# Loading the experts' down matrices from a second engine's queue

**Profile.** The page is one execution under the profiler, slowest core; times in us unless marked ns, Lnnn a source line. Parts: engine busy times, 40 slices in busy tenths (PEclk is TensorE's granted clock), DMA queues, the critical chain, the costliest instruction groups (busy, mean ns, idle before and its releaser), DMA issues.

```text
span 1964.1 us, 22504 instructions
## 1 busy us (share of the span) xinstructions
PE 1570.3 (80%) x9750; PEld 882.6 (45%) x9750; DVE 566.5 (29%) x1110; ACT 283.9 (14%) x607; POOL 45.8 (2%) x24
## 2 busy tenths in 40 slices
PE   9999999876666576569899999999757566666776
PEld 6687688432222232223365877885223222222322
DVE  3654782211111121123335446612211112111211
ACT  3233210210000000001122432102000000000010
POOL 0300000000000000000003000000000000000000
PEclk9999999998888788789999999999888778887889
DMA  8522055699999999999972224276999999999998
GB/s 299 229 93 86 1 206 238 258 384 434 432 432 431 432 432 432 430 428 436 424 306 86 101 113 174 116 306 271 437 433 428 435 429 431 432 436 431 431 419 362
DMA packets 27660, 643.86 MB, mean 328 GB/s; under 512 B 2992, under 2 KB 4528, under 8 KB 7088
## 3 DMA queue, kind: packets, MB, share of 16 engines
q1 hardware_dynamic: 26384, 638.41, 77.0%
q10 hardware_dynamic: 1184, 4.07, 0.6%
HBM read 641.42 MB, written 1.05 MB: 327 GB/s over the span
## 4 chain that ended last, share of the span: by engine, by line
PE 50%; DMA 47%; DVE 2%; issue 1%; DVEq 1%; ACT 0%; SPq 0%; ACTq 0%
DMA region<-w_down_dram 42%; PE ps L1016 11%; PE ps L616 7%; PE ps L679 6%; PE ps L786 6%; PE ps L852 3%; PE ps L951 2%; DMA consts<-consts_dram 2%; DMA ring<-w_gbu_dram 2%; PE ps L642 2%; PE ps L769 1%; PE ps L702 1%; PE ps L657 1%; PE ps L758 1%; PE ps L521 1%; DMA region<-w_down_last_dram 1%
## 5 line engine op out<-in xcount | busy, mean ns | idle before, releaser
L951 PE MATMUL ps<-ring,region 128*32 128x384 f32 (+1 forms) x2872 | 296.5, 547 | 179.2 <-DMA ring<-w_gbu_dram 179.2
L1016 PE MATMUL ps<-region,late 128*32 128x512 f32 x1320 | 217.3, 783 | 143.7 <-DMA region<-w_down_dram 140.0
L951 PEld LDWEIGHTS ps<-ring,region 128*32 128x32 f32 x2872 | 120.9, 126 | 347.9 <-DMA ring<-w_gbu_dram 199.3
L1016 PEld LDWEIGHTS ps<-region,late 128*32 128x32 f32 x1320 | 57.5, 139 | 282.6 <-issue 278.3
L616 PE MATMUL ps<-xnT,ring 128*128 128x256 f32 x768 | 178.3, 380 | 4.3 <-DVE region L1395 2.6
L1777 DVE TENSOR_TENSOR region<-region,ps 128x256 f32<-128x256 f32 x32 | 13.5, 421 | 517.0 <-PE ps L951 517.0
L616 PEld LDWEIGHTS ps<-xnT,ring 128*128 128x128 f32 x768 | 140.6, 190 | 23.9 <-DVE region L1395 4.4
L1036 PE MATMUL ps<-region 128*128 128x512 f32 x240 | 115.8, 615 | 22.4 <-issue 22.4
L1788 DVE COPY region<-ps 128x512 f32<-128x512 f32 x30 | 20.8, 692 | 339.1 <-PE ps L1016 339.1
L951 PE MATMUL ps<-region 128*32 128x384 f32 (+1 forms) x1224 | 102.5, 463 | 0.8 <-DMA region<-w_ga_dram 0.8
L1793 DVE TENSOR_TENSOR x<-x,ps 128x512 f32<-128x512 f32 x120 | 82.5, 687 | 55.2 <-PE ps L1036 55.2
(11 more groups left out here) (249 smaller groups left out, 1553.8 us busy)
## 6 DMA issues: line engine op xcount, KB each, us to landing
region<-w_down_dram SPq DMA_DIRECT2D x28, 5632.0 KB, 32.5
ring<-w_gbu_dram SPq DMA_DIRECT2D x30, 4928.0 KB, 32.8
region<-w_ga_dram SPq DMA_DIRECT2D x14, 6336.0 KB, 36.9
ring<-w_ga_dram SPq DMA_DIRECT2D x11, 6336.0 KB, 36.2
ring<-units_dram SPq DMA_DIRECT2D x26, 2048.0 KB, 7.6
region<-units_dram SPq DMA_DIRECT2D x8, 2048.0 KB, 11.6
ring<-w_ga_dram SPq DMA_DIRECT2D x2, 4288.0 KB, 20.6
ring<-w_ga_dram SPq DMA_DIRECT2D x4, 2112.0 KB, 10.7
```

The costliest lines, as they stand in the source:

```text
L951: m = mm(bank(b, QW[j], rows=CAP, row0=CAP * j), xs[:, i, q * CAP:(q + 1) * CAP], w[i][:, j * FT:j * FT + QW[j]], start=i == 0, stop=i == ...
L1016: m = mm(bank(c, rows=CAP, row0=CAP * j), hT[:, b * P + CAP * j:b * P + CAP * (j + 1)], wd[:, CT * b + j, c * 512:(c + 1) * 512], start=b ...
```

**Old kernel.**

| what | value |
|---|---|
| time, median of 3 runs | 1965.21 us (1964.44 to 1968.96) |
| the profiled execution's own time; its span | 1965.89 us; 1964.1 us |
| busy share of the span | PE 80%, PEld 45%, DVE 29%, ACT 14%, POOL 2% |
| bytes moved by DMA | 643.86 MB, mean 328 GB/s; 638.41 MB of them in SyncE's queue q1, 4.07 MB in ScalarE's queue q10 |
| chain that ended last, by engine | PE 50%, DMA 47% |
| chain that ended last, costliest link | DMA region<-w_down_dram 42% |

**Computes.**

```python
S, D_MODEL, DEPTH, N_EXPERTS, EXPERT_FF = 256, 1024, 2, 16, 1408

def expert_choice_ffn(h, router_w, wg, wu, wd):
    C = max(1, EC_CAPACITY_FACTOR * S // N_EXPERTS)          # 32 tokens per expert
    aff = jax.nn.softmax((h @ router_w).astype(jnp.float32), axis=-1)
    gate, idx = lax.top_k(jnp.swapaxes(aff, 1, 2), C)
    ...
    a = jnp.einsum('becd,edf->becf', xs, wg)
    u = jnp.einsum('becd,edf->becf', xs, wu)
    o = jnp.einsum('becf,efd->becd', jax.nn.silu(a) * u, wd) * gate[..., None].astype(h.dtype)
    o = o.reshape(B, N_EXPERTS * C, D)
    return jax.vmap(lambda oi, ii: jnp.zeros((S, D), h.dtype).at[ii].add(oi))(o, flat_idx)
```

**Change tried.** The loads of `w_down` for experts 1 to 14 of each layer move from SyncE's queue to ScalarE's. Each is issued where ScalarE has passed its own wait for the previous expert's down product, ahead of its copy of that product. SyncE no longer waits for `o_psum` before experts 1 to 14, so its queue holds only `w_ga` and `w_gbu` there. Expert 0's down matrix (in blocks) and expert 15's (in another layout, in five pieces) stay with SyncE. ScalarE's loops over the experts are written out in Python, because the address of the load depends on the expert.

```diff
-                def load_down(e):
-                    sp.dma_start(R[:, 0:NF_TILES * D], w_down[L * E + e]).then_inc(wd_in[0], 16)
-
...
-                    sp.wait_ge(s["o_psum"], L * E + e + FREE)
                     if e < E - 1:
-                        load_down(e)
                         if not last_layer and e >= E - 3:
                             sp.wait_ge(s["gate_a"], L * E + e + 1)
                             load_gate_a(e + 1)
                     else:
+                        sp.wait_ge(s["o_psum"], L * E + e + FREE)
                         for b, (c0, c1) in enumerate(((0, NF_TILES), ...
...
                         act.wait_ge(s["o_psum"], n + 1 + FREE)
+                        if e < E - 2:
+                            act.dma_start(R[:, 0:NF_TILES * D], w_down[n + 1]).then_inc(wd_in[0], 16)
                         af(o_sb[:, 0:512], bank(0), ACT.Copy).then_inc(s["o_act"], 1)
...
-                    with act.Fori(0, E - 1) as e:
+                    for e in range(E - 1):
                         expert(e, False)
...
-                    with act.Fori(0, SPARE_FROM) as e:
+                    for e in range(SPARE_FROM):
                         expert(e, False)
```

**After the run.** The edit cost 0.92% of the run time.

The changed kernel takes 1984.33 us (median of 4 runs, 1984.07 to 1985.57), and the kernel before 1966.49 us beside it (the three runs of the table and one more): 1.0092 times, with a 95% interval of 1.0076 to 1.0108. That is 17.8 us slower. The profiled execution took 1984.51 us, its span is 1982.7 us.

The account below looks back on a forecast made before the run. The prediction took the DMA transfers to bound the experts. With 0 us for removed work and 0 to 3 us for disturbance at the ends of the two stages, it forecast 1966 us, range 1954 to 1984.

Parts of the forecast that it names:

- The transfers set the pace, at 432 GB/s and 40.05 us an expert: In the experts: the 16 DMA engines are always busy, and loading one expert's 17.3 MB takes 40.05 us at 432 GB/s.
- The down matrix lands earlier, the up matrix later, and the queue catches up: In an expert: down lands about 26.7 us after issue, up at first up to 13.35 us later, then at 22 to 27.
- Every load is issued about when it was: In the experts: ScalarE issues down on the same semaphore, and SyncE's next wait ends later than the dropped one anyway.
- SyncE's queue always holds a further load, so the engines stay busy: In the experts: a further load is always queued, so the engines stay busy and the period stays at 40.05 us.
- 0 to 3 us for the disturbance at the ends of the two stages: At the ends of the two stages: the disturbance adds 0 to 3 us, the only nonzero term of the sum.
- The strongest other way: taking turns lowers the engines' rate, 1977 us: Saturated engines: two queues taking turns cost 1% over roughly 1,180 us, 12 us, giving 1977 us; slower had chance 0.25.

**Why the prediction was wrong.**

The forecast was 1966 us, no change, with a range of 1954 to 1984. Measured were 1984.33 us, 1.0092 times the kernel before (1.0076 to 1.0108). That the upper end of the range comes so near is luck: nothing in the prediction worked out a loss of this kind.

The main cause: the DMA engines, which had been busy throughout the experts, ran out of work at two places. Near the end of each layer there is one expert, 12 in layer 0 and 13 in layer 1, behind whose up matrix no gate matrix is queued. There the order of arrival decides whether the engines have work. In one queue the up matrix came first, and the up product ran under the load of the down matrix. With two queues sharing the engines both landed together (in layer 0 at 884.1 and 884.3 us, in layer 1 at 1899.3 and 1900.9 us), and the next load could be issued only when the up product had read its buffer, at 890.6 and 1906.7 us. The bytes missing around the two places are worth 8.0 and 10.9 us, and the span grew by 18.6 us (11.3 us in layer 0 and 7.3 us in layer 1, so the sums agree better than their parts). With only these two down loads moved to the second queue the kernel took 1983.47 us, beside 1965.18 us before; with just these two swapped with their up matrices in a single queue, and no second queue for any expert matrix, it took 1986.18 us, beside 1965.30.

Point by point:

- *The transfers set the pace, at 432 GB/s and 40.05 us an expert.* Right. After the change the middle of layer 0 still runs at 432 GB/s and a DMA share of 1.00. From the up matrix issued at 488.09 us to the ninth one after it, at 848.34 us, an expert takes 360.25 / 9 = 40.03 us.
- *The down matrix lands earlier, the up matrix later, and the queue catches up.* Right in kind. TensorE's wait before an up product grew from 9.26 to 17.66 us in expert 7 of layer 0, and its waits for down matrices fell from 140.0 us in all to 6.3 us. The sizing was rough: an equal share would have landed the down matrix 26.7 us after its issue, and the median was 30.8 us. It was not for want of a share: in expert 7 the second queue moved 57% of the bytes from 660 to 680 us. But from its issue at 654.22 to 658 us it had moved only 0.09 MB, and the prediction counted no time for a load to get under way.
- *Every load is issued about when it was.* Not the up matrix. It waits until the up product before has read the buffer, and that product now runs later: expert 7's up matrix was issued at 646.92 us instead of 635.25, expert 12's at 848.34 instead of 838.37. These 10.0 us are the larger part of the 13.5 us by which expert 12's up matrix landed later. The shared engines can do it without them: with only the two loads moved it was issued at 840.09 us, and its product still started at 886.76, where it started at 870.61 before.
- *SyncE's queue always holds a further load, so the engines stay busy.* This is the step that failed. It was argued from an ordinary expert, where a gate matrix for the next expert but one is queued, and carried to all of them. The code shows the exceptions. In layer 0 experts 13 and 14 share one gate buffer, so that expert 14's gate matrix waits for the gate product of 13. In layer 1 the load of expert 15's gate matrix stands in the program behind expert 14's up matrix, which waits for the up product of 13. Dropping SyncE's wait for the down product lets nothing start earlier there. What the runs showed instead are engines without work: 266 GB/s where there had been 438 (880 to 900 us), and 2 GB/s from 1900 to 1907 us.
- *0 to 3 us for the disturbance at the ends of the two stages.* This term of the sum measured 17.8 us. The place was named, but its size was not worked out from the loads that are queued there. The engines stand still for an up product at each of the two places (6.3 us and 7.3 us here), and the 6.49 us that an up product took in the trace of before would have priced that much.
- *The strongest other way: taking turns lowers the engines' rate, 1977 us.* It is not what happened. With 23 of 28 loads left in the second queue the kernel took 1965.49 us, 0.9999 times before (0.9989 to 1.0009). The Trainium skill's page "DMA: Bandwidth & Descriptors", section "Issuing engines are not separate DMA queues", says that loads issued from several engines run on the same 16 DMA engines and interleave, which saves only the time of issuing. The trace agrees: 432 GB/s with one queue and with two.
- *The written-out loops* were left out of the sum. Alone they took 1965.35 us, 0.9998 times before (0.9989 to 1.0008).

With only the down loads of these two experts put back, 1973.71 us remained, 8.5 us above before. Putting back three more (those of experts 13 and 14 of layer 0 and of expert 14 of layer 1) removed that too, 1965.49 us, so it came from those three. In layer 0 the traces show how: with two put back the up matrix of expert 14 shared the engines with a down matrix, TensorE waited 8.38 us for it up to 951 us, and layer 1 began 4.35 us later than before; with all five put back that wait was gone. In the changed kernel the same product waited 8.71 us, which may be what layer 0 lost beyond its dry place. The two effects do not add up, since two loads moved alone cost 18.3 us, the other 26 alone 8.5 us and all 28 together 17.8 us. How that comes about stays open.

One run was meant to keep the second queue and restore the order, by issuing the two down loads when the up matrix had arrived. It took 1987.45 us: the engines now ran short before the down matrix, by about 5.9 and 4.9 us, and it decides nothing on order against queue. The swap in a single queue does: it has the loss without a second queue.

**What to carry to other kernels.**

In a stream that keeps the DMA engines full, a queue is also an order: check for every load, above all at the ends of loops, which compute step frees the next buffer and what is still queued while that step runs. Here a second queue moved no more bytes in a given time, 432 GB/s as before; it made two loads that had landed 14.4 us apart (expert 12 of layer 0) land together, which hurt because the first one's consumer was to run under the second. A steady-state argument covers the ordinary iterations only; walk through the special cases in the issuing code and count the queued bytes there.

**What was not expected of the hardware.**

The two loads of layer 0's expert 12, issued 7.3 us apart in different queues, landed within about 0.2 us of each other; those of layer 1's expert 13, also issued 7.3 us apart, within 1.6 us. The Trainium skill's page "DMA: Bandwidth & Descriptors", section "Queues, rings and completion order", says that each DMA engine takes turns, packet by packet, between the queues that it has work for. The trace agrees in the main: while both queues had expert matrices on their way (an ordinary expert, 660 to 680 us; queue, packets, MB, share of the 16 engines), ScalarE's queue q10 moved 109 packets and SyncE's q1 102. In bytes q10 got more, 4.91 of 8.59 MB, since its packets were the larger ones on average. The single turns were not resolved.

```profile
q10 hardware_dynamic: 109, 4.91, 57.0%
q1 hardware_dynamic: 102, 3.67, 42.5%
```

From issue to landing a down matrix averages only 187 GB/s (5632 KB in the median 30.8 us), 43% of 432. That is no smaller share of the engines, since the time before its first bytes and after its last is counted in.
